# Moving the token sums, a reciprocal and the weight splits around in the up stage of a four-layer decoder trunk

## The diff under test

Instructions are moved and waits changed; no instruction of arithmetic is added or removed.

- On ACT, at the boundary ahead of an up stage: the root and the copy of `R` come before the second half of the token copies; the square of `R` into `SS` is moved between the two (from the end of iteration 0).
- On ACT and DVE, in iteration 1: `tokens_high` and `tokens_low` stand behind the second unit's step instead of the first's, `sums_high(0)` and `sums_low(0)` behind the fourth's instead of the third's.
- On DVE: the reciprocal of `SS` stands at the end of iteration 0 instead of 10, and waits for the token copies (ahead of which ACT writes `SS`) instead of for the Silus.
- On DVE, in iterations 2 to 9: the split of the third unit ahead stands before the join of the gate pair instead of after `scale_gate`.
- On POOL: the first token sum no longer waits for DVE's four additions of squares.

```diff
--- before.py
+++ after.py
@@ -1636,12 +1636,14 @@
                 if b % 2:
                     tokens(b, 0)
                 split_unit(n0 + AHEAD + 1)
-                if b % 2:
-                    tokens(b, 1)
                 act.wait_ge(stat_rd, 3 * b + 1)
                 act.activation(r4[:, 0:CH], r4[:, 0:CH], ACT.Sqrt, scale=1.0 / D_MODEL, bias=r4[:, 6:7]).then_inc(root_done, 1)
                 if not into_gmlp(b):
                     rows_of_root(b)
+                if b % 2:
+                    act.wait_ge(r_ready, b + 1)
+                    act.activation(SS[:, :], R[:, :], ACT.Square, scale=(P / (RMS_EPS * D_MODEL)) ** 0.5)
+                    tokens(b, 1)
 
             def tokens(b, side):
 
@@ -1965,16 +1967,13 @@
                             ahead(n0, i, 4, j, unit_rows(i == SEVEN_FROM - 1 and j == 2))
                         if i == SEVEN_TO and j < 3:
                             hid_high(*[(0, LOW_BY_VECTOR), (LOW_BY_VECTOR, 2 * SEVEN_TO - 2), (2 * SEVEN_TO - 2, 2 * SEVEN_TO)][j])
-                        if i == SEVEN_FROM - 1 and j == 0:
-                            tokens_high()
                         if j < 2:
                             act.wait_ge(acc_free, i * 4 + o0 + j + 1)
                             act.activation(work[:, j, :], work[:, j, :], ACT.Silu).then_inc(silu_done, 1)
-                        if i == SEVEN_FROM - 1 and j == 2:
-                            sums_high(0)
-                    if i == 0:
-                        act.wait_ge(r_ready, L["b_mid"] + 1)
-                        act.activation(SS[:, :], R[:, :], ACT.Square, scale=(P / (RMS_EPS * D_MODEL)) ** 0.5)
+                        if i == SEVEN_FROM - 1 and j == 1:
+                            tokens_high()
+                    if i == SEVEN_FROM - 1:
+                        sums_high(0)
                     if i == SEVEN_TO:
                         hid_high(2 * SEVEN_TO, FT)
 
@@ -2641,7 +2640,7 @@
 
                 def eps_of_tokens():
 
-                    dve.wait_ge(silu_done, q0 + FT)
+                    dve.wait_ge(tokens_in, 2 * L["layer"] + 2)
                     dve.reciprocal(SS[:, :], SS[:, :]).then_inc(ss_sum, 1)
 
                 def gated(i, p):
@@ -2655,8 +2654,6 @@
                     for j in range(4):
                         if not begun_split(i, j):
                             ahead(n0, i, 4, j, unit_rows(i == SEVEN_FROM - 1 and j == 2))
-                        if i == SEVEN_FROM - 1 and j == 2:
-                            sums_low(0)
                         if i == SEVEN_TO and j == 0:
                             for t in range(LOW_BY_VECTOR):
                                 dve.wait_ge(hid_hi_done, q0 + t + 1)
@@ -2670,10 +2667,12 @@
                             dve.tensor_tensor(work[:, j, :], bank, R[:, :], ALU.mult).then_inc(acc_free, 1)
                         else:
                             gated(i, j - 2)
-                        if i == SEVEN_FROM - 1 and j == 0:
+                        if i == SEVEN_FROM - 1 and j == 1:
                             tokens_low()
-                    if i == SEVEN_TO:
+                    if i == 0:
                         eps_of_tokens()
+                    if i == SEVEN_FROM - 1:
+                        sums_low(0)
 
                 def join(hn, dst, x, x0, y0, y1, outer, then):
 
@@ -2721,13 +2720,11 @@
 
                     ahead(n0, i, 4, 0, unit_rows(up))
                     ahead(n0, i, 4, 1)
-                    if not up:
-                        ahead(n0, i, 4, 2, unit_rows(not last))
+                    ahead(n0, i, 4, 2, unit_rows(not last))
                     join_gate(i, hg)
                     if up:
                         sums_low(hg + 1)
                         scale_gate(i)
-                        ahead(n0, i, 4, 2, unit_rows(not last))
                         ahead(n0, i, 4, 3)
                         join_up(hg + 1)
                         if not last:
@@ -2928,7 +2925,6 @@
 
                     done = tokens_base(L)
                     pool.wait_ge(tokens_in, 2 * L["layer"] + 1)
-                    pool.wait_ge(sq_dve, 4 * L["b_mid"])
                     b11, b12 = a_full[:, 0:DT // 2, 0:HALF], a_full[:, 0:DT // 2, HALF:SEQ]
                     b21, b22 = a_full[:, DT // 2:DT, 0:HALF], a_full[:, DT // 2:DT, HALF:SEQ]
                     pool.tensor_tensor(t_full[:, 0, :, :], b12, b11, ALU.subtract).then_inc(s_sum, 1)
```

## The program it belongs to

```python
def rms_norm(x, g):
    y = x32 * lax.rsqrt(jnp.mean(x32 * x32, axis=-1, keepdims=True) + RMS_EPS)
    return (y * g.astype(jnp.float32)).astype(x.dtype)

def swiglu_ffn(h, w_gate, w_up, w_down):
    return (jax.nn.silu(h @ w_gate) * (h @ w_up)) @ w_down

for i in range(DEPTH):                     # DEPTH = 4
    a = rms_norm(h, norm_g[i, 0])
    m = gmlp / nsa / retention mixer of a  # by i mod 3
    h = h + rms_norm(m, norm_g[i, 1])
    f = swiglu_ffn(rms_norm(h, norm_g[i, 2]), w_gate[i], w_up[i], w_down[i])
    h = h + rms_norm(f, norm_g[i, 3])
```

## Where the time went without the edit

| | |
|---|---|
| Median of 3 runs | 2729.8 us (2727.53 to 2730.89) |
| The profiled execution | 2730.89 us, span 2729.2 us |
| PE, busy share | 99% |
| DVE, ACT, POOL, busy share | 65%, 44%, 33% |
| Granted TensorE clock, mean | 0.999 |

### Its profile

The page is one execution under the profiler, slowest core; times in us unless marked ns, Lnnn a source line. Parts: engine busy times, 40 slices in busy tenths (PEclk is TensorE's granted clock), DMA queues, the critical chain, the costliest instruction groups (busy, mean ns, idle before and its releaser), DMA issues. The chain is left out here.

```text
span 2729.2 us, 42964 instructions
## 1 busy us (share of the span) xinstructions
PE 2714.9 (99%) x16648; PEld 2392.6 (88%) x16648; DVE 1765.0 (65%) x2413; ACT 1191.6 (44%) x1977; POOL 909.5 (33%) x630
## 2 busy tenths in 40 slices
PE   9999999999999999999999999999999999999999
PEld 7888899888888889988888888899888888899988
DVE  4464789836658678973655455789825465589943
ACT  5322544525257664452443433544424332454522
POOL 0021557403113455640321221556402021366421
PEclk9999999999999999999999999999999999999999
DMA  5323233433620123343332223233433333233331
GB/s 173 93 82 96 70 96 106 122 99 110 167 64 2 32 70 109 100 122 94 106 93 75 87 77 101 70 100 102 119 99 107 94 85 92 72 93 108 107 107 65
DMA packets 448413, 256.81 MB, mean 94 GB/s; under 512 B 9728, under 2 KB 431984, under 8 KB 448112
## 3 DMA queue, kind: packets, MB, share of 16 engines
q1 hardware_dynamic: 446944, 251.69, 32.4%
q10 hardware_dynamic: 1296, 2.75, 0.3%
HBM read 248.11 MB, written 2.10 MB: 92 GB/s over the span
## 5 line engine op out<-in xcount | busy, mean ns | idle before, releaser
L2028 DVE SCALAR_TENSOR_TENSOR w_lo<-w_raw,w_hi 128x1024 fp32r<-128x1024 f32 (+1 forms) x461 | 671.8, 1460 | 487.8 <-ACT w_hi L1497 486.4
L1497 ACT ACTIVATE w_hi<-w_raw 128x1024 fp32r<-128x1024 f32 (+1 forms) x460 | 456.1, 994 | 554.5 <-PE acc L683 480.9
L681 PE MATMUL acc<-a_hi,w_hi 128*128 128x512 f32 (+1 forms) x1304 | 485.4, 372 | 0.4 <-DVE g_lo L2465 0.4
L683 PE MATMUL acc<-a_hi,w_lo 128*128 128x512 f32 (+1 forms) x1304 | 478.3, 367 | 0.0
L682 PE MATMUL acc<-a_lo,w_hi 128*128 128x512 f32 (+1 forms) x1112 | 406.1, 365 | 0.0
L683 PEld LDWEIGHTS acc<-a_hi,w_lo 128*128 128x128 f32 x1304 | 246.1, 189 | 40.7
L681 PEld LDWEIGHTS acc<-a_hi,w_hi 128*128 128x128 f32 x1304 | 246.4, 189 | 39.9 <-DVE g_lo L2465 1.2
L683 PE MATMUL acc<-hid_hi,w_lo 128*128 128x512 f32 (+1 forms) x704 | 264.5, 376 | 0.0
L682 PE MATMUL acc<-hid_lo,w_hi 128*128 128x512 f32 (+1 forms) x704 | 264.5, 376 | 0.0
L681 PE MATMUL acc<-hid_hi,w_hi 128*128 128x512 f32 (+1 forms) x704 | 264.5, 376 | 0.0
L2773 POOL TENSOR_TENSOR SS<-SS,sq 128x512 f32<-128x512 f32 x55 | 73.3, 1333 | 571.4 <-ACT sq L1538 571.1
(11 more groups left out here) (466 smaller groups left out, 6703.0 us busy)
## 6 DMA issues: line engine op xcount, KB each, us to landing
w_raw<-ffn_w_gate SPq DMA_DIRECT2D x88, 512.0 KB, 4.1
w_raw<-ffn_w_up SPq DMA_DIRECT2D x88, 512.0 KB, 4.0
w_raw<-gm_w_in SPq DMA_DIRECT2D x64, 512.0 KB, 4.0
w_raw<-ffn_w_down SPq DMA_DIRECT2D x64, 512.0 KB, 3.9
w_raw<-ret_w_in SPq DMA_DIRECT2D x48, 512.0 KB, 3.8
w_raw<-gm_w_out SPq DMA_DIRECT2D x32, 512.0 KB, 3.9
w_raw<-ffn_w_down SPq DMA_DIRECT2D x32, 384.0 KB, 3.4
w_raw<-nsa_w_in SPq DMA_DIRECT2D x21, 512.0 KB, 4.2
```

Of the source, the lines that this page charges most:

```text
L681: pe.matmul(o_bank, lhs_hi, rhs_hi, start=start, stop=False)
L683: return pe.matmul(o_bank, lhs_lo, rhs_hi, start=False, stop=stop)
L1497: act.activation(w_hi[:, slot, rows_of, :], w_raw[:, slot, rows_of, :], ACT.Copy).then_inc(hi_done, 1)
L2028: dve.scalar_tensor_tensor(w_lo[:, slot, rows_of, :], w_raw[:, slot, rows_of, :], 1.0, w_hi[:, slot, rows_of, :].bitcast(f32), ALU.mult, A ...
```

## Expected

TensorE, busy 2714.9 of 2729.2 us, was taken as the bound. Entry and iterations, 4 x (6.3 + 5.3) = +46 on the profiled 2730.9, gave 2777; the median lies 1.1 lower: 2776 us, range 2742 to 2803.

## Timing with the edit

Run time went up by 2.4%.

The changed kernel takes 2792.6 us (median of 4 runs, 2792.1 to 2797.0) against 2729.7: 1.0235 times as long, 95% interval 1.0218 to 1.0252. The forecast was 2776, with a range of 2742 to 2803. The profiled execution takes 2796.0 us and has a span of 2794.2 us, 65.0 more than before.

A forecast was written before the change was run, and what follows sets the result against it.

The forecast's parts named there:

- four points of what would show it: Expected signs: waits at L824, unit 5, first s_lo and iterations 4 to 9; L833's wait 0.3 us or less.
- the fourth: Iterations 4 to 9: PE waits 0.5 to 1 us for s_lo; the w_lo ahead of the gate join takes 1.7.
- my own case: Whole kernel: both the stage's entry and iterations 2 to 9 cost, 2762 to 2790 us; chance 45%.
- the rival of the doubled iterations: Iterations 2 to 9 cost double, 28 us on top, 2804, if POOL gets one turn more in each; chance 13%.
- Step 1: Boundary: POOL's first token sum goes ahead of DVE's third square sum; L824 +1.95 us, L833 +1.6.
- Step 2: Boundary to unit 5: square of R and second token copies behind R delay w_lo; PE at +3.45 us.
- Step 3: Unit 5 to first s_lo: reciprocal early, splits late; another +0.55 us, then +2.25 at the first s_lo.
- Step 4: Iterations 2 to 9: third w_lo ahead of the gate join, net +0.9 us an iteration, +5.3 a layer.
- the chain: Iterations 2 to 9: DVE, POOL and ACT, said to hardly wait for PE, carry the net +0.9 us an iteration.

The follow-up runs named there:

- kernel with a quarter of the sums: Kernel before with the third split ahead of the gate join in iterations 2 to 9, POOL's weight sums there a quarter made, rest zeroed: 2729.8 us, 1.0000.
- three additions: Kernel before, POOL's first token sum waiting for three of DVE's four additions of squares instead of four: 2738.7 us, 1.0036.

## Review

### Why the prediction was right, and where it was not

The direction came out, and so did the place of every wait. Of the four points of what would show it, three are in the rows above as told. Of the fourth, the `w_lo` ahead of the gate join takes 1.78 us as expected, but PE's waits in iterations 4 to 9 are 0.6 to 1.5 us where 0.5 to 1 was said. The median, 2792.6, is inside the range (2742 to 2803) but above my own case (2762 to 2790). The range reached that far up for the rival of the doubled iterations, whose mechanism did not occur; that it held the result is in part luck. By its own steps, with the clock's part set apart (layer 3):

- **Step 1** (POOL's wait): L824 +1.95 forecast, +2.03 measured; L833 +1.6, +1.52. The kernel with this alone shows the same, +1.5.
- **Step 2** (ACT's order): +3.45 at unit 5, measured +3.27; alone, without step 1, +1.26, as unit 5's slack is then used only once.
- **Step 3** (reciprocal, iteration 1): +0.55 and +2.25, measured +0.74 and +2.18. Neither of its two halves costs anything alone.
- **Step 4** (third split ahead of the join): this is the step that missed, and its term was mis-sized. Forecast were 5.3 us a layer; measured are 7.8 with the move alone (8.2 in layer 0) and, in the changed kernel without the clock's part, 7.9 to 9.0. The gate join does come 1.7 us or a little more later, as forecast. What was wrong is that 0.8 would come back in each iteration, and that the chain "hardly waits for PE".

The length of an iteration is set by a ring that goes through PE: the up half on PE, POOL's first sum for the next gate join (which waits until PE has used the sums before it), the `w_lo` that stand among POOL's sums, the gate join, the `s_lo`, and PE's next up half. In the kernel before, from PE's up half at 459.30 on:

```profile
471.15 1.99 POOL L2916 TENSOR_TENSOR s_full<-w_raw 128x512 f32<-128x512 f32 x1 [2.90 <-PE tr L683]
...
475.85 0.68 DVE L2684 TENSOR_TENSOR work<-st,sq 128x512 f32<-128x512 f32 x1
```

The changed kernel, layer 3, DVE, POOL and PE:

```profile
2564.91 0.68 DVE L2683 TENSOR_TENSOR work<-st,sq 128x512 f32<-128x512 f32 x1
...
2568.31 0.38 PE L681 MATMUL acc<-t_hi,s_hi 128*128 128x256 f32 x1 [1.07 <-DVE s_lo L2629]
...
2573.32 1.35 DVE L2027 SCALAR_TENSOR_TENSOR w_lo<-w_raw,w_hi 128x1024 fp32r<-128x1024 f32 x1 [2.13 <-ACT w_hi L1497]
2574.61 0.68 DVE L2683 TENSOR_TENSOR work<-acc,sq 128x512 f32<-128x512 f32 x1
...
2580.16 1.94 POOL L2913 TENSOR_TENSOR s_full<-w_raw 128x512 f32<-128x512 f32 x1 [2.95 <-PE tr L683]
...
2580.86 5.73 DVE L2027 SCALAR_TENSOR_TENSOR w_lo<-w_raw,w_hi 128x512 fp32r<-128x512 f32 x3
2586.51 0.68 DVE L2683 TENSOR_TENSOR work<-st,sq 128x512 f32<-128x512 f32 x1
...
2589.17 2.49 DVE L2629 SCALAR_TENSOR_TENSOR s_lo<-s_full,s_hi 128x512 fp32r<-128x512 f32 x4
...
2589.91 0.39 PE L681 MATMUL acc<-t_hi,s_hi 128*128 128x256 f32 x1 [1.20 <-DVE s_lo L2629]
```

POOL's sum comes 11.85 us behind the up half in both (459.30 to 471.15, 2568.31 to 2580.16), so POOL's sums are not drawn forward. From it to the gate join it is 4.70 us before and 6.35 after in these rows, then 2.6 to 2.7 to the `s_lo` in both. The rest of the ring is equal, and before the change it had a slack of 0.35 to 0.96 us in iterations 5 to 9. So an iteration costs what the gate join comes later less that slack: 1.3 us, not 0.9, in iterations 5 to 8, 0.8 up to iteration 4, 1.8 up to iteration 9, nothing up to iteration 3 (the move alone, layer 1). The forecast took the slack off once a layer; taking it off in every iteration makes up for about half of the 0.8 that did not come back.

What did come back lies off the ring. The last `w_lo` ahead of the up join takes 1.35 instead of 1.81, and the up join follows the gate join after 9.6 to 9.7 us instead of 10.1 to 10.2, which PE never notices. Where the half `w_lo` stood, DVE now idles 2.13 us for `w_hi` (0.42 before): the work was in the shadow of another engine, and taking it out gives the shadow back as idle time.

- **What no step had: PE's clock.** 8.2 us in the profiled execution. The sum priced a stall at its own length; the matmuls behind it at half the clock are extra.

The profiled execution took 2796.0, the sum made against the one of before was 2777: 19.0 us are missing. Step 4 is 13.1 of it (34.3 in the four layers instead of 21.2) and the clock 8.2, less the 2.97 in the attention mixer and 0.4 at the entry; some 1 us stays unassigned. The two misses lie on the same side. The median lies 3.4 lower than the profiled execution. The rival in which the iterations cost double (2804, 12.3 a layer where 7.9 to 9.0 were measured) is nearer in the total than 2776, but not by its mechanism: POOL gets no extra turn, nothing is given back.

The rule of DVE and POOL excluding each other, on which steps 1 to 3 rest, held in every kernel. Of some 4000 overlaps of a split on DVE with a sum on POOL in the 14 traces, all but 13 end in the order of issue, and in those 13 the two starts lie within 0.05 us of each other. It also held in the point that was not used. In the kernel with a quarter of the sums, a `MEMSET` of POOL (472.37) runs under the first of two `w_lo`, which takes an undisturbed 1.23 us. POOL's small sum issued at 483.40, 0.24 behind a `w_lo`, takes 1.30 us instead of 0.46. The Trainium skill, "SBUF — State Buffer", section "Who interferes with whom", has both: a DVE instruction with two SBUF inputs contends with a GpSimd one that reads SBUF, not with one that only writes it. The trace agrees.

### What to carry to other kernels

Between two engines that exclude each other, a wait can be what puts the urgent instruction first; before removing one, list what the freed engine will be issued ahead of, two places down the queue. Find the ring that sets the period, and the engine that closes it: here a delay on the ring cost its length less the slack in every iteration, and what came sooner off the ring bought nothing. A move out of another engine's shadow gave nothing back, and moves that cost nothing one by one can cost together, since they live on the same slack: add up the delays against the slack, not the measured times. A stall of PE costs its length and possibly the slower matmuls behind it.

### What the runs showed that was not expected

The clock's drops follow PE's stalls irregularly. Stalls of 1.9 to 2.2 us stood at L824, at L833 or at the first `s_lo` in 28 places of five profiled executions (the changed kernel 8, without the iterations' move 8, POOL's wait removed 4, put back 4, three additions 4); behind 14 of them the clock was granted at half for 3.4 us, behind the other 14 it was not, in like layers of like kernels. Behind the 20 stalls of 0.7 to 1.6 us at unit 5 and at the first `s_lo` there was none. A drop costs 1.0 to 1.6 us here, so by my estimate the changed kernel's eight long stalls can add anything from 0 to some 12 us. The Trainium skill, "TensorE: Matmul & The Clock Gate", section "The HAM clock gate", says that the array's clock follows how busy TensorE has been and has two levels only; the stretches at 0.50 and 1.00 agree with two levels.

A second one: POOL and DVE took 2.7 us from each other in the four `t_lo` of each layer, and moving DVE's work later by three microseconds cost only one, because it fell clear of POOL.
